# Moving the old tile's last tokens and 12 u rows from two projections into the mixing behind them

## What was changed

The projections of tiles 2 to 4 and 5 to 8 host u rows 0 to 115 alone (before: the old tile's last 48 or 64 tokens, and all 128 u rows). The mixing behind each takes these last tokens and u rows 116 to 127 in its first half; after that half comes the old tile's normalisation (on VectorE), then the turn, and the 128 tokens of the new tile follow (before: the whole mixing was spread over these 128 tokens alone). A new table of shares, "turned", places the work.

```diff
+DOTS = GELU[0][1] + 4
...
+    "turned": {"start": (12, 0, 0), "norm": (0, 0, 0), "prep": (0, 2, 0), "raw": (4, 1, 0), "inv0": (3, 1, 0), "T": (2, 1, 0),
+               "X": (2, 1, 0), "r": (0, 0, 0), "o": (0, 0, 0), "raw2": (0, 0, 4), "inv02": (0, 0, 4), "T2": (0, 0, 2),
+               "X2": (0, 0, 2), "r2": (0, 0, 4), "o2": (0, 0, 6), "M": (0, 0, 3), "y": (0, 0, 3), "mix": (0, 0, 3), "w_out": (0, 0, 2),
+               "h1": (0, 0, 5), "w_sc": (0, 0, 1.2), "top": (0, 0, 1), "cand": (0, 0, 3), "best": (0, 0, 1.5)},
...
+        if hf == 0 and kind == "turned":
+            w["mid"] = (0, 0, 0)
...
                     if hf == 0:
                         at("prep")
+                    elif peer.plan.early:
+                        peer.tensor_turn(pe, bank[5])
...
                     at("o", hf)
-                    if hf == 0 and peer.plan.early:
-                        peer.tensor_turn(pe, bank[5])
...
                     if hf == 0:
                         at("prep")
+                    elif peer.plan.early:
+                        peer.scalar_turn(act, bank[5])
+                        peer.sync_mid(act)
...
                     if hf == 0 and peer.plan.early:
+                        peer.vector_mid(v)
                         peer.vector_turn(v)
...
+        self.weighed = int(bool(u) and u[1] >= DOTS)
...
-        v.wait_ge(self.S["act_done"], e + 1)
+        v.wait_ge(self.S["act_done"], e + 1 - self.plan.weighed)
...
-        pe.wait_ge(S["weight"], 2)
+        pe.wait_ge(S["weight"], 2 - self.plan.weighed)
...
-            ([2, 3, 4], dict(tail=(0, 80, P), u=(1, 0, SLOTS))),
-            (2, dict(head=(1, 0, P))),
+            ([2, 3, 4], dict(u=(1, 0, DOTS))),
+            (2, dict(tail=(0, 80, P), u=(1, DOTS, SLOTS), head=(1, 0, P), early=True)),
...
-            ([5, 6, 7, LAST], dict(tail=(3, 64, P), u=(4, 0, SLOTS))),
-            (5, dict(head=(4, 0, P))),
+            ([5, 6, 7, LAST], dict(u=(4, 0, DOTS))),
+            (5, dict(tail=(3, 64, P), u=(4, DOTS, SLOTS), head=(4, 0, P), early=True)),
...
-            points = project_points(some) if mixed is None else checkpoint_weights("series" if "u" in parts else "tokens")
+            points = project_points(some) if mixed is None else checkpoint_weights("turned" if "early" in parts else "series" if "u" in parts else "tokens")
```

More of the change, by code:

```diff
@@ L980, in checkpoint_weights @@
         w["y", n] = t["y"]
-    w["mid"] = (0, 0, 0)
+    if kind != "turned":
+        w["mid"] = (0, 0, 0)
     w["mix"] = t["mix"]
@@ L1663, in _ @@
                     at("o", hf)
-                    if hf == 0 and peer.plan.early:
-                        peer.scalar_turn(act, bank[5])
                 b = U.ready(act, "BCT")
@@ L1689, in _ @@
                 at("mix")
-                peer.sync_mid(act)
+                if not peer.plan.early:
+                    peer.sync_mid(act)
                 for n in range(8):
@@ L1941, in _ @@
                     sample_states()
-                peer.vector_mid(v)
+                if not peer.plan.early:
+                    peer.vector_mid(v)
                 at("mix")
```

## The program it belongs to

```python
idx = i1 * N_KEYS + i2
gate = jax.nn.softmax(cv, axis=-1)
act = jax.nn.gelu(jnp.einsum('thkd,td->thk', u_tab[idx], xb).astype(jnp.float32), approximate=False)
return jnp.einsum('thk,thkd->td', (gate * act).astype(xb.dtype), v_tab[idx])
...
hp = layer_norm(ALPHA * hp + ff[:n_p].reshape(hp.shape), ln2_g[l], ln2_b[l])
```

## Baseline

| quantity | value |
|---|---|
| time, median of 3 runs | 4796.41 us (4794.96 to 4816.24) |
| profiled execution, own time / span | 4810.59 us / 4808.8 us |
| busy: TensorE, VectorE, GpSimd, ScalarE | 70%, 64%, 53%, 15% |
| mean granted TensorE clock | 0.824 of full speed |
| DMA moved | 1498.92 MB, mean 312 GB/s |

### Profiler output for the unedited kernel

One profiled execution on the slowest core, in us unless ns is written; L12 is line 12 of the kernel. 1 busy time (PEld: TensorE's weight loads), 2 busy tenths in 40 slices (PEclk: granted clock), 3 DMA queues, 4 the chain that ended last, 5 costly groups with the idle time before them and its releaser, 6 DMA issues. The chain is left out here.

```text
span 4808.8 us, 52978 instructions
## 1 busy us (share of the span) xinstructions
PE 3359.9 (70%) x17757; PEld 1929.8 (40%) x17757; DVE 3053.8 (64%) x6832; ACT 722.8 (15%) x2596; POOL 2525.8 (53%) x2240
## 2 busy tenths in 40 slices
PE   7978477699887576565699988757666564565426
PEld 6666363255462462253244446245235212321101
DVE  5634897498544896588468753489658845764370
ACT  2141210111210210210022121021021001000000
POOL 1000255565644455686656554445568658736775
PEclk9988778799989678777899998867877786677758
DMA  5563578899968689999999886878999998879997
GB/s 203 192 200 104 200 275 333 322 391 350 383 228 332 250 312 379 379 325 368 365 335 356 305 334 221 327 272 308 378 378 327 365 361 298 314 290 364 384 371 289
DMA packets 460859, 1498.92 MB, mean 312 GB/s; under 512 B 53232, under 2 KB 115504, under 8 KB 448016
## 3 DMA queue, kind: packets, MB, share of 16 engines
q0 software_dynamic: 317952, 1141.01, 64.2%
q1 hardware_dynamic: 121424, 331.93, 18.5%
q10 hardware_dynamic: 21216, 22.61, 1.5%
HBM read 1456.60 MB, written 55.52 MB: 314 GB/s over the span
## 5 line engine op out<-in xcount | busy, mean ns | idle before, releaser
L2221 POOL DMA_INDIRECT e_ring<-peer_u,e_idx x1024 | 1178.9, 1151 | 969.2 <-issue 395.4
L2221 POOL DMA_INDIRECT e_ring<-peer_v,e_idxT x1024 | 1139.8, 1113 | 781.1 <-PE e_ff L2396 388.7
L2396 PE MATMUL e_ff<-e_ring,e_strips 128*32 128x512 f32 x4096 | 648.5, 765 | 546.4 <-DMA e_ring<-peer_v,e_idxT 431.0
L2288 DVE CUSTOM_DVE_ANT_0 e_ring<-e_ring,e_x 128x1024 f32<-128x1024 f32 x640 | 765.2, 1225 | 262.3 <-DMA e_ring<-peer_u,e_idx 258.4
L391 PE MATMUL p_ps<-p_hT,p_w 128*128 128x256 f32 (+2 forms) x1728 | 564.8, 481 | 0.0
L2396 PEld LDWEIGHTS e_ff<-e_ring,e_strips 128*32 128x32 f32 x4096 | 144.7, 127 | 938.7 <-issue 936.4
L2288 DVE CUSTOM_DVE_ANT_0 e_ring<-e_ring,e_ff 128x1024 f32<-128x1024 f32 x384 | 448.8, 1216 | 19.0 <-DMA e_ring<-peer_u,e_idx 17.4
L391 PEld LDWEIGHTS p_ps<-p_hT,p_w 128*128 128x128 f32 x1728 | 326.7, 194 | 204.7 <-issue 124.8
L414 PE MATMUL p_ps<-p_w,p_hT 128*128 128x512 f32 (+1 forms) x576 | 251.8, 600 | 0.0
L1353 PE MATMUL bank<-X,atp 128*128 128x128 f32 (+1 forms) x1120 | 170.7, 306 | 86.6 <-DVE XT L1797 72.8
L1367 PE MATMUL bank<-T,XT 128*128 128x128 f32 (+1 forms) x1088 | 165.6, 302 | 90.9 <-DVE T L1805 90.9
(11 more groups left out here) (399 smaller groups left out, 4999.7 us busy)
## 6 DMA issues: line engine op xcount, KB each, us to landing
p_w<-w_in SPq DMA_DIRECT2D x156, 512.0 KB, 6.9
wbuf<-wc SPq DMA_DIRECT2D x56, 1024.0 KB, 8.2
wbuf<-w_out SPq DMA_DIRECT2D x40, 1024.0 KB, 11.1
e_ring<-peer_v,e_idxT POOLq DMA_INDIRECT x1104, 6.6
atp<-w_out SPq DMA_DIRECT2D x16, 1024.0 KB, 9.9
kb_kdec<-w_out SPq DMA_DIRECT2D x16, 1024.0 KB, 12.2
atp<-wc SPq DMA_DIRECT2D x16, 1024.0 KB, 8.2
e_ring<-peer_u,e_idx POOLq DMA_INDIRECT x1024, 6.5
```

What stands on the lines that cost most here:

```text
L2221: g.indirect_dma_start(out=self.ring[:, plan.slot(i), :], out_offset=None, in_=table[:, :], in_offset=at, bounds_check=NEXP - 1, oob_is_er ...
L2288: v.tensor_tensor_reduce(out=self.ring[0:U, i, :], in0=self.ring[0:U, i, :], in1=x[0:U, :], scale=1.0, scalar=0.0, op0=ALU.mult, op1=ALU.a ...
L2396: last = nc.tensor.matmul(self.ff[i][32 * j:32 * j + 32, :], self.strips[:, p.strip_of[t] % NSTRIP, j, 31 - s:63 - s], self.ring[:, self.s ...
```

## Measured

The edit cost 0.97% of the run time.

The changed kernel takes 4849.62 us (median of 5 runs, 4841.88 to 4855.43); the kernel before, timed again beside it, 4805.96 us. The ratio is 1.0097, with a 95% interval of 1.0078 to 1.0116: about 44 us slower. The profiled execution of after took 4841.88 us (span 4840.0), against 4810.59 us before.

A forecast was written before the change was run, and what follows sets the result against it. It took TensorE, with VectorE close behind, to bound the projections and TensorE's serial chain the mixings. Costs of 114 us less 72 us back made 42 us slower, taken as 30 for idle time filled: 4826 us, range 4762 to 4880.

The forecast's parts named there:

- what the projections give back: Two projections: without the tail, 12 u rows, normalisation and final turn, 30 us back in the first, 42 in the second.
- what the mixings cost: Two mixings behind the projections: the moved work costs 52 and 62 us, 114 us together.
- turn, dots and crowd: Two mixings: 44 us for normalisation and turn, dots, and the new tokens' DMA behind the turn.
- the discount at the end: Mixings: part of the token work fills TensorE's idle 57 us, so 30 us slower is taken instead of 42.
- TensorE's token matmuls: Projections: 0.63 us a token; without the tail TensorE loses 30 us in the first and 40 us in the second.
- VectorE close behind as the next limit: Projections: VectorE loses 15 us of dots and about 8 us of normalisation, so it soon limits.
- the turn at the end: Projections: its removal counted within the 30 and 42 us expected back, with no size of its own.
- TensorE's serial chain: Mixings: TensorE is busy about 80% in serial inversion levels, so tokens cost nearly their full 30 and 40 us.
- normalisation and turn: Mixings: they stand between the two halves on the engine that feeds the second, about 12 us a stage.
- the dots: Mixings: the moved u rows' dots hide in part and cost 5 us a stage.
- 128 tokens behind the turn: Mixings, after the turn: all new tokens land where the DMA is already at 1.00, 5 us a stage.
- The strongest way to the other side: Mixings: tokens fit wholly into idle TensorE time, cost falls to 44 us, time 4768 us; faster by over 0.5%: 0.24.

## Review

### Why the size of the forecast was wrong

The kernel became 44 us slower because the mixings, into which the work was moved, grew by 116.4 us, and the projections that it left gave back 71.8. Two parts make it up. The turn (the weights' step between the u rows and the v rows of a tile), 12 of the 128 u rows with their dots, and the new shares, which put the new tile's 128 tokens behind the turn, cost the mixings 33.5 us and gave the projections nothing: with these alone, the tokens left where they were, the kernel took 4841.75 us (1.0080 of before). The 112 moved tokens and their normalisations then freed 73.7 us in the projections and cost 82.9 us in the mixings, 9 us net.

- **The direction and the sum of the terms.** The forecast put 72 us on what the projections give back and 114 us on what the mixings cost, 42 us net. The traces show 71.8 and 116.4 us, 44.6 net. That both sums came out within 3 us is in part luck: below them the tokens, with their normalisations, cost the mixings 82.9 us where 70 were put for the tokens alone, and turn, dots and crowd 33.5 us where 44 were put with the normalisations, and the projections' 72 us had other reasons than the forecast gave.
- **The step that failed: the discount at the end.** The forecast then took 12 us off, for token work that would fill TensorE's idle time in the mixings, and gave 30 us, 4826 us in all. The idle time was no reserve: it grew, from 62.9 and 59.2 us in the two mixings to 79.1 and 90.8 us, and the tokens cost these stages 82.9 us where the forecast, with the discount, left 58. In the first part of the mixing of tile 5 TensorE got 21.5 us more work, and its waits for gathers grew from 1.7 to 36.0 us on top of it. With the tokens' matmuls cut to 32 of 512 columns a half, the two mixings lost only 4.6 us together: most of the matmuls' time does hide, but in waits that the tokens' own gathers bring. Of the 24 us between forecast and measurement these 12 are the forecast's error; 10 come from the kernel before, which took 4805.96 us beside the changed one and 4796.41 us when the forecast was made; the rest is the sum's own 2 us.
- **Projections: the right total from partly wrong reasons.** The forecast credited 70 us to TensorE's token matmuls, with VectorE close behind as the next limit, and counted the turn at the end as a gain. In the kernel before, token matmuls cut to 32 columns gave 27.6 us by themselves, a lower bound for the matmuls. Taking 14 us of dots and the turn out of each projection gave nothing: 374.5 and 458.4 us against 375.1 and 456.0. So VectorE's dots weren't the limit, and the turn at the end was no gain. The other 46 us came with the rest of the tokens' work, their gathers (at a DMA share of 0.98 and 0.93) and normalisations above all; which of these it was stays open.
- **Tokens in the mixings: near the forecast's size, by another mechanism.** The forecast said that TensorE's serial chain pays for them. What paced them, by the traces, was the supply. The cost lies in the first parts of the mixings, up to ScalarE's copy of the first half's delta: 26.2 and 50.1 us more than with the turn moved and the tokens left. In that part of the mixing of tile 5, 71 gathers went out nearly back to back at 1.46 us each, while GpSimd waited only 6.1 us for buffers, TensorE 36.0 us and VectorE 39.0 us for gathers, and the DMA share was 0.98. Cutting the bytes of the tokens' gathers to a quarter let the DMA share fall to 0.58, but the part only from 115.0 to 108.1 us. Cutting the rows to a quarter, with the same bytes as in that run, gave 104.9 us. Thin token matmuls gave 106.6 us, tokens placed later 114.1 us. GpSimd's time per gather hardly changed in any of them; that it is the limit behind the bytes is the reading of these traces, not shown by a run that takes it away.
- **The turn and the crowd behind it.** The forecast put 12 us a stage on normalisation and turn, 5 on the dots and 5 on 128 tokens behind the turn. With only the new shares, and no turn moved, the mixings cost 11.9 and 7.6 us, so the crowd of 128 tokens alone is 9.8 a stage where 5 was expected. Turn and dots together are 7.0 a stage, where 17 was expected with the normalisation (which stayed in the projections in that run): the two errors cancel in part. The wait of TensorE for the turn's weights was 5.2 and 6.2 us in the trace.

The strongest way to the other side, tokens that fit wholly into idle TensorE time of the mixings, failed for the same reason as the discount: the mixings grew by 46.4 and 70.0 us.

### What to carry to other kernels

Before moving work into a stage that looks half idle, look at the part of it where the work will land, and at the engine that feeds it: GpSimd, 53% busy over the whole span of the kernel before, was issuing gathers nearly back to back in just the part that got the tokens. A stage on which several engines are nearly full needn't get shorter when one of them is relieved: here 14 us less of VectorE gave nothing, thinner token matmuls on TensorE gave 27.6 us. Test it by taking that one engine's work away. A discount for idle time needs a row that shows the idle engine waiting for nothing that the new work also needs.

### What the runs showed of the hardware

- An indirect gather cost GpSimd nearly the same in the three sizes run here: typically 0.99 us (mean 1.07) for 128 rows of 4 KB, 1.00 us (1.12) for 128 rows of 1 KB and 0.90 us (1.01) for 32 rows of 4 KB, with 0.30 us between two.
- With thinner matmuls in the first parts of the mixings TensorE's granted clock fell there from 0.87 and 0.84 to 0.71 of full speed, that is, more of the time at the lower of its two levels (1.2 and 2.4 GHz), with TensorE busy 56 and 55 instead of 70 and 78 us. Part of what was taken from TensorE was so given back: for tile 5 the same 670 weight loads took 51.1 instead of 45.7 us.
